# A retention state tile of four heads and half a key, with value rows broadcast once per sample

**Profile.** How to read it: one execution, slowest core, us unless ns; L and a number is a source line. 1 busy time by engine, 2 the same in 40 slices (tenths; PEclk the granted TensorE clock), 3 DMA queues, 4 the chain that set the end, 5 groups by cost and what they waited for, 6 DMA issues and landing times.

```text
span 1255.6 us, 18012 instructions
## 1 busy us (share of the span) xinstructions
PE 1185.2 (94%) x7398; PEld 776.4 (62%) x7398; DVE 385.5 (31%) x696; ACT 237.3 (19%) x449; POOL 100.3 (8%) x127
## 2 busy tenths in 40 slices
PE   6999999999889999999998399999999999999996
PEld 5888888778666766888887154444444444444442
DVE  1203572385323334232111752222211222222222
ACT  2112124123422222321001311111111111111112
POOL 0001120000332322000000400000000000000000
PEclk9999999999999999999999689999999999999999
DMA  8774566675688889335356738999999999999981
GB/s 282 241 256 143 171 210 225 195 244 136 215 273 310 293 279 307 127 126 185 103 167 241 292 135 313 394 394 394 394 394 395 394 394 394 394 394 394 394 310 37
DMA packets 187948, 343.36 MB, mean 273 GB/s; under 512 B 7640, under 2 KB 91864, under 8 KB 187896
## 3 DMA queue, kind: packets, MB, share of 16 engines
q1 hardware_dynamic: 172288, 287.95, 64.2%
q0 software_dynamic: 14464, 52.68, 12.2%
q10 hardware_dynamic: 1152, 2.10, 0.4%
HBM read 320.47 MB, written 22.20 MB: 273 GB/s over the span
## 4 chain that ended last, share of the span: by engine, by line
PE 89%; DVE 6%; ACT 2%; DMA 1%; issue 1%; POOL 0%; DVEq 0%; ACTq 0%
PE psum L988 35%; PE psum L686 18%; PE psum L710 9%; PE psum L648 6%; PE psum L1038 4%; PE psum L723 4%; PE psum L1193 2%; PE psum L997 2%; ACT arena L1240 2%; DVE arena L1808 2%; PE psum L1007 1%; PE psum L1181 1%; DVE arena L1553 1%; DMA arena<-arena 1%; PE psum L1132 1%
## 5 line engine op out<-in xcount | busy, mean ns | idle before, releaser
L988 PE MATMUL psum<-arena 128*128 128x264 f32 x2048 | 473.4, 388 | 0.0
L988 PEld LDWEIGHTS psum<-arena 128*128 128x128 f32 x2048 | 386.1, 190 | 82.2 <-issue 18.6
L1240 ACT ACTIVATE arena<-psum 128x256 f32<-128x256 f32 (+3 forms) x276 | 117.9, 442 | 632.4 <-PE psum L988 263.2
L686 PE MATMUL psum<-arena 128*64 128x512 f32 x1024 | 228.9, 598 | 0.9 <-ACT arena L1240 0.9
L686 PEld LDWEIGHTS psum<-arena 128*64 128x64 f32 x1024 | 73.4, 138 | 141.7 <-issue 141.6
L710 PE MATMUL psum<-arena 128*64 128x512 f32 x512 | 113.4, 595 | 11.1 <-ACT arena L1240 11.1
L1801 DVE SCALAR_TENSOR_TENSOR arena<-arena,psum 128x256 f32<-128x256 f32 x32 | 13.5, 422 | 346.4 <-ACT arena L1240 346.4
L648 PEld LDWEIGHTS psum<-arena 128*128 128x128 bf16 x2304 | 70.7, 99 | 28.0 <-issue 28.0
L1654 DVE SCALAR_TENSOR_TENSOR arena<-arena 128x512 f32<-128x512 f32 x64 | 54.8, 916 | 105.5 <-ACT arena L1240 90.4
L1240 ACT ACTIVATE arena<-arena 128x1024 f32<-128x1024 f32 (+7 forms) x67 | 58.7, 903 | 150.6 <-DVE arena L1694 84.8
L710 PEld LDWEIGHTS psum<-arena 128*64 128x64 f32 x512 | 35.3, 137 | 78.9 <-issue 64.0
(11 more groups left out here) (233 smaller groups left out, 641.5 us busy)
## 6 DMA issues: line engine op xcount, KB each, us to landing
arena<-in_w_gate SPq DMA_DIRECT2D x64, 1024.0 KB, 13.5
arena<-in_w_up SPq DMA_DIRECT2D x64, 1024.0 KB, 14.1
arena<-in_w_down SPq DMA_DIRECT2D x64, 1024.0 KB, 12.8
arena<-in_w_in SPq DMA_DIRECT2D x48, 1024.0 KB, 5.3
arena<-in_state_ret POOLq DMA_DIRECT2D x16, 1024.0 KB, 6.8
out_ret_s<-arena POOLq DMA_DIRECT2D x16, 1024.0 KB, 7.6
arena<-in_w_mem_kv SPq DMA_DIRECT2D x8, 1024.0 KB, 9.5
arena<-in_cache_mem_k POOLq DMA_DIRECT2D x8, 1024.0 KB, 5.9
```

The costliest lines, as they stand in the source:

```text
L686: mm = pe.matmul(psum[64 * a:64 * a + SLOTS, 2, :], XgT[:, half, k, :], w[:, :, 256 * a:256 * a + 256], start=k == 0, stop=k == KT - 1)
L988: mm = pe.matmul(ps(task)[:, 0:T], w[:, k, (i % 2) * P:(i % 2 + 1) * P], rhs[:, k, :], start=k == 0, stop=k == KT - 1 and not two)
L1240: steps.did(nc.scalar.activation(out, in_, func, **kw), sem)
```

**Timings so far.**

| | us |
|---|---|
| timed executions, median of 3 | 1263.0 (1254.23 to 1269.84) |
| the profiled execution, its span | 1255.6 |
| TensorE busy in the span | 1185.2 (94%) |
| state products on TensorE, first start to last start | 333.1 to 500.2 |
| VectorE's state updates, first start to last start | 330.3 to 496.4 |
| TensorE busy between 330 and 390 | 53.19 of 60 |
| TensorE busy between 390 and 450 | 60.00 of 60 |

**Computes.**

```python
# shapes: state_ret (1, 8, 4, 256, 512); one step per sample, chunk length 1
o = (einsum('bhnm,bhmv->bhnv', att, vc)
     + einsum('bhnk,bhkv->bhnv', qc * q_decay[..., None], s))
s = s * s_decay[:, None, None] + einsum('bhmk,bhmv->bhkv', kc * k_decay[..., None], vc)
```

**Modification.** A state tile now holds all four heads and one half of the key (i = 0 or 1) of a sample. The four products of a tile go to four different 32-column groups of TensorE, where they were two groups used twice. ScalarE decays per head and signals per head. Both halves of `vb` now hold the value rows of one sample, broadcast once for both tiles; so they are fetched after the sample's second tile, ahead of the next sample, both together, and behind the load of a state. The count of value row transfers and broadcasts stays at 16, as do bytes of state and the number of tiles.

```diff
@@ load_state
-                b, hp = n_state(s)
-                src = dram["state_ret"][b, 2 * hp:2 * hp + 2].rearrange("h (i p) v -> p (h i) v", p=P)
+                b, i = n_state(s)
+                src = dram["state_ret"][b].rearrange("h (i p) v -> i p h v", p=P)[i]
@@ v_broadcast
                 if s >= 2:
-                    pool.wait_ge(st_updated, s - 1)
+                    if s % 2 == 0:
+                        pool.wait_ge(vb_used, s // 2)
+                    else:
+                        pool.wait_ge(st_updated, s - 1)
                 nc.gpsimd.partition_broadcast(vb[:, s % 2, :], v_row0[0:1, :], P).then_inc(v_bcast, 1)
@@ GpSimd's loop over tiles
             for s in range(2 * NS):
-                b, hp = n_state(s)
+                b, i = n_state(s)
                 pool.wait_ge(st_updated, s + 1)
-                dst = outs["ret_s"][b, 2 * hp:2 * hp + 2].rearrange("h (i p) v -> p (h i) v", p=P)
+                dst = outs["ret_s"][b].rearrange("h (i p) v -> i p h v", p=P)[i]
                 pool.dma_start(dst, st[:, s % 3]).then_inc(st_out[s % 3], 16)
-                if s + 2 < 2 * NS:
-                    v_broadcast(s + 2)
-                    if s >= 1:
-                        load_state(s + 2)
+                if 1 <= s and s + 2 < 2 * NS:
+                    load_state(s + 2)
+                if i == 1 and b + 1 < NS:
+                    v_broadcast(2 * b + 2)
+                    v_broadcast(2 * b + 3)
@@ TensorE
-                    for i in range(2):
-                        for h2 in range(2):
-                            h = 2 * hp + h2
-                            mm = pe.matmul(psum[32 * h:32 * h + NS, 7, :], QM[:, 2 * h + i, b, :],
-                                           st[:, s % 3, 2 * h2 + i, :],
-                                           start=b == 0 and i == 0, stop=b == NS - 1 and i == 1)
+                    for h in range(HEADS):
+                        mm = pe.matmul(psum[32 * h:32 * h + NS, 7, :], QM[:, 2 * h + i, b, :], st[:, s % 3, h, :],
+                                       start=b == 0 and i == 0, stop=b == NS - 1 and i == 1)
@@ ScalarE
-                    for h2 in range(2):
-                        v = st[:, s % 3, 2 * h2:2 * h2 + 2, :]
-                        run(v, v, ACT.Copy, st_decayed, scale=GAMMA[2 * hp + h2])
+                    for h in range(HEADS):
+                        v = st[:, s % 3, h, :]
+                        run(v, v, ACT.Copy, st_decayed, scale=GAMMA[h])
@@ VectorE
-                    dve.wait_ge(v_bcast, s + 1)
-                    dve.wait_ge(st_decayed, 2 * s + 2)
-                    for h2 in range(2):
-                        for i in range(2):
-                            ...
+                    for h in range(HEADS):
+                        if h % 2 == 0:
+                            dve.wait_ge(v_bcast, 2 * b + h // 2 + 1)
+                        dve.wait_ge(st_decayed, HEADS * s + h + 1)
+                        x = st[:, s % 3, h, :]
+                        add = V.scalar_tensor_tensor(x, vb[:, h // 2, (h % 2) * DV:(h % 2 + 1) * DV],
+                                                     kT[:, 2 * h + i, TP + b:TP + b + 1], x, ALU.mult, ALU.add)
+                        if h == 1 and i == 1:
+                            did(add, vb_used)
+                        elif h == 3:
+                            did(add, st_updated)
+                        else:
+                            did(add)
```

More of the change, by code:

```diff
@@ L546, in build_program @@
         st_decayed, st_updated, st_read = sem("st_decayed"), sem("st_updated"), sem("st_read")
+        vb_used = sem("vb_used")
         s_out = [sem("s_out_0"), sem("s_out_1")]
```

**Forecast.** TensorE was taken to bound the stretch, with the state chain close beside it; samples of 24.5 instead of 21.5 us end it 15 us later, swallowing the 14 us gain. Predicted 1277 us, range 1252 to 1296.

**Outcome.** New time over old: 1.0134, so slower.

The changed kernel took 1278.5 us (median of 4 runs, 1275.84 to 1281.15) against 1262.4 us, a ratio of 1.0134 with a 95% interval of 1.0083 to 1.0184: 1.3% slower. The profiled execution's span is 1273.6 us.

The account below looks back on a forecast made before the run.

Parts of the forecast that it names:

- late value rows: On GpSimd, both rows of the next sample are requested only after a sample's second update; that sample cannot update before they land.
- TensorE's products halve, some 14 us: On TensorE, state products busy 30.2 us should take half with four column groups instead of two, some 14 us less.
- The gain is worth nothing unless tiles arrive earlier: The chain of state tiles runs beside TensorE with little slack, so its saving counts only if tiles arrive earlier too.
- A sample takes about 24.5 us, and the chain ends near 512 us: Chain of state tiles: from a second update near 341 us, seven samples of 24.5 us end at 512, against 497.
- The second row: Second value row transfer of a sample on GpSimd, nothing ahead of it: 4.2 us plus issue, then 1.3 us of broadcast.
- The first row: First value row transfer of a sample, behind a store and a load: 8 us, then 1.3 us of broadcast.
- The wait of the load for the earlier store, with GpSimd's own issue: From a sample's second update, about 5 us until GpSimd may load, then 1 us of issue.
- The four additions of the second tile: VectorE's four additions of a sample's other tile, counted after two additions of 0.75 us, closing the per-sample sum.
- TensorE ends the stretch 15 us later because it waits for state updates: TensorE, waiting in its fixed order, ends the stretch 15 us later, and its gain of 14 us disappears into waits.
- The other side, 1252 us with rows that land in 4.2 us each: Alternative: rows land in about 4.2 us each, a sample takes 21 us or less, chain ends near 488, time near 1252.

**Why the prediction was right.**

The forecast was 1277 us, in a range of 1252 to 1296, with the gain on TensorE swallowed by late value rows. The kernel took 1278.5 us against 1262.4. The main cause is that lateness: both value rows of a sample are asked for only after the second update of the sample before, and VectorE waits 118.0 us for them in all. That this costs time is shown by three runs. With rows fetched for the first sample only, the changed kernel took 1248.9 us; with all rows fetched and broadcast but not waited for, 1255.6 us; and the kernel before, with its own tiles and only the late order of the rows, took 1271.5 us, where it took 1260.2 unaltered beside that run. So the cause was forecast rightly. That the time came out within 2 us is in part luck: 12.8 us of it came on a path that the prediction did not have, told in the fourth point.

- *TensorE's products halve, some 14 us.* Right: they were busy 30.2 us and are busy 17.6 us, and eight records took 1.82 us with two column groups and take 0.97 us with four. The Trainium skill, "TensorE: Matmul & The Clock Gate", section "Why this matters for your kernels", says that matmuls with few weight columns (8 here) run at the same time when their outputs start at different 32-partition offsets of PSUM; the trace agrees, with a factor of 1.88 from two groups to four.
- *The gain is worth nothing unless tiles arrive earlier.* It fits: before the change the last store started at 497.42 us and TensorE took the last product at 499.02, so the chain had 1.6 us of slack there. From the first state loads to the last product, the stretch of 183.6 us shrinks by 11.9 us when only the first sample's rows are fetched, and grows by 18.4 with all of them. The faster products with tiles that come as before were not tried.
- *A sample takes about 24.5 us, and the chain ends near 512 us.* Right in sum: the first stores of a sample are on average 24.8 us apart ((512.00 - 338.60) / 7), and the last two stores start at 512.00 and 515.54 us. The average holds a first interval of 19.3 us; the other six were 24.4 to 27.0. The prediction's own terms add up to 25.8 us, of which it used 24.5, and they were off against each other. The second row was put at 4.2 us; it took 1.1 to 2.7 us after its issue, with no load or store issued between the first row and it. The first row was put at 8 us and took 6.5 to 12.0, on average 8.8, behind a store and a load. The wait of the load for the earlier store, with GpSimd's own issue, was put at 5 us; from the second store to the load it was 1.7 to 8.4 us, on average 3.4, and in three samples of seven TensorE's read of the tile ended it and not the store. The four additions of the second tile were put at 3 us; in three samples of seven that update followed about 6 us after the first.
- *TensorE ends the stretch 15 us later because it waits for state updates.* The size was near, 18.4 us, but the path was wrong, and this is the step that failed. Of its 32.8 us of waits, 24.7 were for masks of the prompt's attention, which need no state and stood behind late updates in VectorE's fixed order. With the masks put ahead of those updates the kernel took 1265.3 us, 12.8 us less than the changed kernel (1278.1 us when it was run again, unaltered). So the path that the prediction had, waits for state updates alone, ends near 1265 us, in its range but 12 us under its forecast. Without the effect of the masks the rows, with their fetching and their lateness, thus cost the 16 us between 1248.9 (rows for the first sample only) and 1265.3.
- How the masks lengthen the chain is settled in part. The link through ScalarE, whose decays stood behind an eviction that waited for the mask, does not carry it alone: with the decays put first the kernel took 1276.9 us. The state loads then waited longer for TensorE to read its tiles (11.1 us instead of 5.1), and with the masks first they did not wait for it at all. How much of the 12.8 us is that, and how much is TensorE's clock, which was granted at 0.94 in the middle of the stretch and at 0.99 with the masks first, was not tried apart.
- *The other side, 1252 us with rows that land in 4.2 us each.* The first row took more than that each time, so it did not come about.

**What to carry to other kernels.**

Sharing one fetch between two tiles moves it from "one tile ahead" to "behind the last use"; with no third buffer it became a wait in the chain here (a third buffer was not tried), so count when the buffer comes free and what stands in the queue before the refill. Before trusting a faster engine, find the loop beside it: here it had 1.6 us of slack at its last tile, and a gain of 12.6 us had nowhere to go. And look at what else stands behind a late instruction in each engine's fixed order: work that does not need the late data can be what stops the busiest engine.

**What the runs showed of the hardware.**

TensorE paid for its waits twice. After a wait of 7.56 us for a mask the next pair of 256-column records took 1.22 us, where later pairs took 0.59, and the next sixteen 264-column records 5.23 us, where a later set took 3.83. The granted clock was 0.50 from 433.40 to 434.45, the lower of the two levels (1.2 of 2.4 GHz), 0.70 on average from 434.88 to 440.00, and 1.00 from 441.67 to 445.30. In the stretches from 330 to 390, 390 to 450 and 450 to 520 us it was 0.89, 0.94 and 0.93, where before the change it was 0.97, 1.00 and, to 502 us, 1.00.

VectorE's additions got faster by waiting: 743 to 753 ns each, against a mean of 916 and up to 1726 before, so 44.4 us busy instead of 54.8. Before, twelve of the sixteen tiles had a broadcast of GpSimd during their four additions, and the four took 3.64 to 3.72 us; in the other four tiles they took 2.74. In the changed kernel no addition runs beside a broadcast. With the rows fetched but not waited for they meet again, and single additions take up to 1234 ns. The Trainium skill, "SBUF — State Buffer", section "SBUF: two separate sides", describes a port pair that VectorE and GpSimd share, with one of them fully blocked while the other holds it. The trace fits that: single additions are lengthened by up to 1 us, beside broadcasts of 1.29 us and more, and before the change only in tiles that meet one. No run here isolates it.
